# All eight convolution blocks put behind the last GLU block

## The edit

The table places all eight convolution blocks behind GLU block 7, in both stretches, where five (first stretch) and five (second stretch) of them stood between the GLU blocks. The band weights of block 0 are built behind GLU block 6 (one before the first entry of the table), those of the others one block ahead of their use.

```diff
-CONV_AFTER = [{2: [0], 3: [1], 4: [2], 5: [3], 6: [4], 7: [5, 6, 7]}, {3: [0], 4: [1], 5: [2, 3], 6: [4], 7: [5, 6, 7]}]
+CONV_AFTER = [{7: list(range(8))}, {7: list(range(8))}]
```

## The program it belongs to

```python
h = rms_norm(x, norm1_g) * (1 + scale1) + shift1
proj = h @ w_in + b_in                      # 2048 -> 8192
a_in, s_in, gates = jnp.split(proj, [2 * D_CONV, 2 * D_CONV + 2 * D_SGU], axis=-1)

# branch A
a_val, a_gate = jnp.split(a_in, 2, axis=-1)     # 1024 channels each
a = a_val * jax.nn.sigmoid(a_gate)              # GLU
a = causal_dwconv(a, conv_dw_w, conv_dw_b)      # depthwise, width 31
a = jax.nn.silu(layer_norm(a, conv_ln_g, conv_ln_b))   # over all 1024 channels
y_a = a @ w_conv_out

# branch B: gelu, layer norm of v, 128x128 position mixing, u * v, projection -> y_b
merged = sigmoid(g_a) * y_a + sigmoid(g_b) * y_b
x = x + gate1 * (merged @ w_out)
# then up-projection, depthwise conv of width 3, silu(gate) * value, down-projection
```

## Baseline

| what | value |
|---|---|
| time, median of 3 runs | 3708.68 us (3540.16 to 4215.41) |
| time of the profiled execution | 3540.1 us |
| its span, slowest core (core 1) | 3538.6 us (cores: 3525.7 to 3538.6) |
| mean granted TensorE clock, by core | 0.977 to 0.995 |
| TensorE busy | 3392.9 us, 96% of the span |
| VectorE busy | 1513.4 us, 43% |
| ScalarE busy | 971.3 us, 27% |
| chain that ended last: TensorE at L566 (all dense products) | 88% |
| the same, TensorE at L644 (convolution) | 1% |
| one load of w_in or w_ada | 512.0 KB; 7.6 and 11.0 us to landing (median) |

### Profiler output for the unedited kernel

The page is one execution under the profiler, slowest core; times in us unless marked ns, Lnnn a source line. Parts: engine busy times, 40 slices in busy tenths (PEclk is TensorE's granted clock), DMA queues, the critical chain, the costliest instruction groups (busy, mean ns, idle before and its releaser), DMA issues.

```text
span 3538.6 us, 58288 instructions; the slowest of 8 cores (3525.7 to 3538.6 us)
## 1 busy us (share of the span) xinstructions
PE 3392.9 (96%) x22016; PEld 2033.5 (57%) x22016; DVE 1513.4 (43%) x2624; ACT 971.3 (27%) x1712; POOL 331.3 (9%) x629
## 2 busy tenths in 40 slices
PE   3599999999999999999999999999999999999997
PEld 1277766666664665655644664444456465564663
DVE  3055522222753553545555552212275354453545
ACT  3234311111530321323342441111153032130332
POOL 1110111110011000011010000000000000001000
PEclk7599999999999999999999999999999999999998
DMA  9984876566466444556377354445544544535444
GB/s 193 167 146 90 150 145 108 108 110 147 72 120 102 74 69 67 94 126 120 68 157 155 87 103 95 78 78 97 108 82 67 83 84 64 86 67 84 77 65 120
DMA packets 131601, 364.10 MB, mean 103 GB/s; under 512 B 19968, under 2 KB 38528, under 8 KB 131328
## 3 DMA queue, kind: packets, MB, share of 16 engines
q0 software_dynamic: 90000, 306.52, 50.0%
q1 hardware_dynamic: 41328, 53.86, 5.0%
HBM read 624.69 MB, written 16.78 MB: 181 GB/s over the span
## 4 chain that ended last, share of the span: by engine, by line
PE 91%; DMA 5%; DVE 1%; ACT 1%; SPq 1%; issue 1%; POOL 0%; DVEq 0%; ACTq 0%; POOLq 0%
PE bank L566 88%; DMA slot<-w_ada 3%; PE bank L644 1%; DMA slot<-w_in 1%; PE bank L581 1%; ACT h L929 1%; DMA A<-xT 1%; SPq L1458 1%; DVE long L1013 0%; SPq L1436 0%; DVE A L1361 0%; PE bank L715 0%; PE bank L795 0%; DVE A L1332 0%; DVE A L1350 0%
## 5 line engine op out<-in xcount | busy, mean ns | idle before, releaser
L566 PE MATMUL bank<-h,slot 128*128 128x344 bf16 (+5 forms) x12832 | 2024.6, 319 | 12.7 <-DMA slot<-w_in 12.4
L566 PEld LDWEIGHTS bank<-h,slot 128*128 128x128 bf16 x12832 | 1244.9, 97 | 759.3 <-issue 14.6
L566 PE MATMUL bank<-B,slot 128*128 128x512 bf16 (+2 forms) x4096 | 856.4, 366 | 0.0
L1315 DVE SCALAR_TENSOR_TENSOR tmp<-bank,vecs_s,tmp 128x342 f32<-128x342 f32 (+1 forms) x1056 | 555.7, 568 | 541.6 <-ACT tmp L965 540.7
L566 PEld LDWEIGHTS bank<-B,slot 128*128 128x128 bf16 x4096 | 400.3, 98 | 428.7 <-issue 2.1
L965 ACT ACTIVATE tmp<-bank,vecs_s 128x342 f32<-128x342 f32 (+1 forms) x528 | 334.7, 635 | 1116.2 <-PE bank L566 1110.8
L1332 DVE SCALAR_TENSOR_TENSOR A<-bank,dv,A 128x512 f32<-128x512 f32 x256 | 192.1, 750 | 387.2 <-PE bank L566 386.9
L1250 DVE TENSOR_TENSOR tmp<-tmp,bank 128x344 f32<-128x344 f32 (+2 forms) x80 | 46.5, 582 | 446.5 <-PE bank L566 446.5
L566 PE MATMUL bank<-A,slot 128*128 128x344 bf16 (+2 forms) x1280 | 236.6, 337 | 0.0
L1371 POOL DMA_DIRECT2D slot<-w_up x176 | 92.9, 528 | 1064.4 <-PE bank L566 1055.0
L566 PEld LDWEIGHTS bank<-A,slot 128*128 128x128 bf16 x1280 | 124.5, 97 | 98.8
(11 more groups left out here) (115 smaller groups left out, 1508.5 us busy)
## 6 DMA issues: line engine op xcount, KB each, us to landing
slot<-w_up POOLq DMA_DIRECT2D x176, 512.0 KB, 5.8
slot<-w_in POOLq DMA_DIRECT2D x112, 512.0 KB, 7.6
slot<-w_ada POOLq DMA_DIRECT2D x96, 512.0 KB, 11.0
slot<-w_dn POOLq DMA_DIRECT2D x128, 352.0 KB, 4.9
slot<-w_cs POOLq DMA_DIRECT2D x32, 512.0 KB, 5.4
slot<-w_out POOLq DMA_DIRECT2D x32, 512.0 KB, 7.4
slot<-xT POOLq DMA_DIRECT2D x32, 512.0 KB, 4.6
A<-xT SPq DMA_DIRECT2D x16, 528.0 KB, 16.9
```

Source lines behind the costliest of these rows:

```text
L566: last = e.matmul(out, lhsT=l, rhs=r, start=(i == 0), stop=(i == len(pairs) - 1))
L1315: e.scalar_tensor_tensor(out=t_, in0=bank("up", s, q, f, i, half)[:, tap:tap + n], scalar=V("fdw", jj * 3 + tap), in1=t_, op0=ALU.mult, op ...
```

## Expected

The prediction took TensorE to set the time in both places touched. Removing waits and slow groups (4.4 + 1.5 + 6.0 + 1.5 = 13.4 us) and adding 1 us for VectorE gave 3540 - 13.4 + 1 = about 3528 us, range 3517 to 3546.

## Timing with the edit

New time over old: 0.996, so close to no change.

In the measured comparison the changed kernel takes 0.996 of the time before, 95% interval 0.9942 to 0.9979: faster by about 14 us, by 20.5 and 7.4 us at the ends of the interval. The runs after took 3526.7, 3528.21 and 3528.44 us, those before 3539.43 to 3541.27 us; their medians differ by 12.2 us. The chip ran part of the executions of nearly every kernel here with one die at a lower granted clock (up to 4215 us before, 4034 us after), and these are left out of all times given. The forecast was 3528 us.

A forecast was written before the change was run, and what follows sets the result against it.

The forecast's parts named there:

- Both waits: TensorE's waits before convolution 7, 4.39 us (first stretch) and 6.0 us (second), should go with 33.9 us of groups ahead.
- The slow matmuls behind each wait: After each wait, two convolution groups at 1.90 us instead of 1.16 cost about 1.5 us per stretch; should go.
- VectorE's band weights: In the convolutions, VectorE's 1.28 us per band against TensorE's 1.21 per group, four bands ahead; charged 1 us in all.
- The sum: Whole kernel: 13.4 us gained from waits and slow groups, 1 us charged for VectorE, from 3540 to about 3528 us.
- The way to a slower kernel: First-stretch GLU blocks need 158 GB/s; with only 119, five wait for weights, 24 us lost, about 3551 us; no chance given.

## Looking back

### Why the prediction held, and where its terms were off

**The main cause.** The gain is the end of one wait in each stretch, and of the slow matmuls behind it. The last convolution block needs its 16 small regrouping transfers, which SyncE issues one after another in about 11.3 us once the last GLU block is complete, and the kernel before had only 9.7 us of other convolutions (two blocks) to put ahead of it. TensorE stood for 5.1 and 6.1 us on core 4 (4.4 and 6.0 on core 1; 3.0 to 5.1 and 5.8 to 6.4 over the eight cores). With all eight blocks behind the last GLU block there are seven blocks, 34 us, ahead of the last one, and it waits for nothing. Shown by leaving the transfers of block 7 out with every convolution in its old place, which took 3523.9 us against 3540.6 (ratio 0.9952, with an interval that overlaps that of the change, 0.996); and by taking one convolution block away from in front of the last one, which made the two waits 9.7 and 10.3 us long on core 7 and the kernel 9.2 us slower.

**Both waits would go, as 28 groups, 33.9 us, stand ahead of the last block.** Right. No wait of the convolution on a transfer is left in the trace after.

**The slow matmuls behind each wait, charged at 1.5 us per stretch.** Right in kind, somewhat too small. On core 1, from which the price was taken, the third group begins 4.09 us after the first in the first stretch (312.85 to 316.94) and 4.22 us in the second (2009.17 to 2013.39), where two groups at full clock take 2.42: 1.7 and 1.8 us. The price counted the convolution's slow matmuls and left out those of the sums, 0.42 us instead of 0.27. On core 4 the same reading gives 1.9 us (312.21 to 316.57) and 2.0 us (2008.56 to 2012.94), over the eight cores 1.3 to 2.7 us. The granted clock fell to the lower of its two levels (1.2 instead of 2.4 GHz) after TensorE had stood (5.1 and 6.1 us on core 4, 3.0 us at the least on any core), and on core 4 was back from the third group on. The Trainium skill, "TensorE: Matmul & The Clock Gate", section "Part 1: The HAM clock gate", puts it as "the default state is throttled, and activity releases the throttle"; by that rule, the trace agrees. With the transfers of block 7 left out and every convolution in its place, the slow groups were gone together with the wait.

**VectorE's band weights, charged at 1 us in both stretches together.** Right in kind, wrong in place and size: 0 in the first stretch, 1.4 us in the second. Its pitch, 1.27 us a band against TensorE's 1.205 us a group, was read rightly within 0.01 us, and so was the lead of four bands. In the first stretch VectorE starts on the fifth band 1.3 us behind the first convolution, and the lead lasts for all 28. In the second it first has two products of the final norm to do, each of 0.7 us, starts 2.6 us behind, and from the tenth group on TensorE follows its pitch: 22 groups x (1.269 - 1.205) = 1.4 us.

**The sum.** Forecast: 4.4 + 1.5 + 6.0 + 1.5 - 1 = 12.4 us. The same terms measured on core 1, from which it was made: 4.4 + 1.7 + 6.0 + 1.8 - 1.4 = 12.5 us. So the forecast came this close by luck: the slow groups were priced 0.5 us too low and VectorE's bands 0.4 us too low, and the two cancel. On core 4, the slowest in the profile after, the terms are 5.1 + 1.9 + 6.1 + 2.0 - 1.4 = 13.7 us, and there the first product of `v` behind the second stretch's convolutions begins 2017.69 - 2003.56 = 14.1 us earlier. The comparison of times gives 14 us by its ratio and 12.2 us by the medians, with an interval of 7.4 to 20.5 us: it does not tell these sums apart.

**The way to a slower kernel: weights that come too late once the GLU blocks follow each other without a gap.** It did not come true. The blocks were forecast to need 158 GB/s in 15 us. From 183 to 273 us on core 4 the transfers moved 158 to 197 GB/s, with the transfer engines' share (which can pass 1 in this view) 1.00 to 1.07 in the first three windows of 15 us and 0.87 to 0.91 in the last three, and TensorE stayed busy in every one of them. The margin looks thin; how thin was not tried.

**What did not matter.** That convolutions stand between GLU blocks costs nothing that these runs show. Moving two blocks per stretch instead of five gave 3524.4 us, ratio 0.9955, a gain no smaller than from moving them all. The other three moves of each stretch bought nothing, and in the second stretch they made TensorE follow VectorE's bands for 23 groups instead of 4.

### What to carry to other kernels

When an engine's last block of work needs a chain that starts only with the block before it, measure that chain (here 11.3 us of issuing and 1.4 to 3.1 us from the last issue to the last landing, and in one stretch 1.8 us behind another job of the same queue) and keep just more independent work than that back to put ahead of it; more brings nothing, and in a long run of the same kind of work the next engine in line may set the pace. Before closing gaps that other work had filled, compare the bytes per block with the time that will be left for them. A wait costs more than its length when TensorE runs slowly afterwards, so price it with the matmuls behind it.

### What the runs showed of the hardware

The 16 transfers of a block are only 16.5 KB each, 264 KB in all. Their cost was the issuing: 0.59 to 0.7 us apiece on one queue, one after the other, unchanged by the change (11.28 and 11.27 us). The transfer engines were 0.37 busy on core 4 while the second stretch's were issued and landed (1996 to 2008.5 us), and 0.62 in the first stretch (296 to 312.2 us), beside the weight loads; there the last one took 3.5 us from its issue to its landing, in the second stretch 1.8. The Trainium skill, "DMA: Bandwidth & Descriptors", section "Rules for kernel authors", advises to coalesce small transfers, since under 64 KB one pays mostly overhead; by that rule, the trace agrees: a 16.5 KB transfer took 5.6 us (median) from issue to landing, a 352 KB load of `w_dn` 4.9. Whether fewer, larger transfers or a second issuing queue would end the wait as well was not tried, nor whether the second stretch's wait would be 1.8 us shorter with the stores of the result behind the transfers in SyncE's program.

How long TensorE ran slowly did not follow the length of the wait. In the kernel before, after a wait of 3.79 us (core 3, first stretch) three groups took 2.10, 2.14 and 1.44 us, after one of 6.12 us (core 4, second stretch) two took 2.08 and 2.02, and then 1.15 again. With one convolution block fewer ahead of the last, core 7 had groups of 2.10 and 1.68 us after a wait of 9.65 us, and 2.08, 2.12 and 1.79 us after one of 10.26 us.
